# Latent attention on one core: where the next step's scores stand among this step's transposes

## The chip, the core and the metric

The kernel runs on one core of a Trainium2 chip. The metric is the device time of one execution, in microseconds (us). The engines are TensorE (PE for its matmuls and transposes, PEld for its weight loads), VectorE (DVE), ScalarE (ACT), GpSimd (POOL) and SyncE (SP); each works through its own list of instructions in the written order, and they wait for one another on semaphores.

## The reference, cut to what matters

The program is a two-layer hybrid block followed by a second, larger block. The change lies in the attention of the first block, which is swept in blocks of 128 queries:

```python
def block_attention(q, k, v):
    ...
    def one_block(qi):
        s = jnp.einsum('bqgrd,bkgd->bgrqk', qi, k).astype(jnp.float32) * scale
        p = jax.nn.softmax(s, axis=-1).astype(v.dtype)
        return jnp.einsum('bgrqk,bkgv->bqgrv', p, v)
...
    o_mla = block_attention(q_mla, jnp.concatenate([k_mla, k_mla_c], axis=1),
                            jnp.concatenate([v_mla, v_mla_c], axis=1))
...
    o_gqa = block_attention(q_gqa, jnp.concatenate([k_gqa, k_gqa_c], axis=1),
                            jnp.concatenate([v_gqa, v_gqa_c], axis=1))
```

There are 1024 queries and 1024 + 256 = 1280 keys. The six latent heads ("mla") have queries and keys of 64 + 32 = 96 entries; the six grouped heads ("gqa") of 64. Values have 64 entries. In the first layer the 256 context positions are queries too, over the 256 context keys alone. All is in 32-bit floats.

## The kernel before

**Steps.** `attention_steps` (L738) lists the attention of one layer as a sequence of steps. One step is a pair of heads (p = 0, 1, 2, the heads of a pair being s = 0 and s = 1) and one tile of 128 queries. First come the latent steps, then the grouped ones. A wide step has all 1280 keys; each pair has eight of them. In layer 0 each pair then has two context steps with 256 keys. So the latent half has 24 wide and 6 context steps in layer 0 and 24 wide steps in layer 1, and the grouped half has as many.

**What a step does.** Scores of head s go into slot s of PSUM (1536 columns each). VectorE takes their maximum (`top`, L931), ScalarE the exponential and its sum (`exp`, L902), which frees the slot. The 20 blocks of 128x128 probabilities of a wide step are then transposed by TensorE in five groups of four (`turn`, L854). Groups 0, 2 and 4 go into one PSUM bank, from which ScalarE copies them (L907); groups 1 and 3 go into a second bank, from which VectorE copies them (L935). A group waits until the copy of the group before it in its bank is done. The products with the values (`values`, L867, L871) then read the copies; they begin when the copy of group 3 is done and reach that of group 4 a little past half way. `mixed` (L950, L952) multiplies the result into the gate and frees the second bank.

**Who does what in which order.** The order is written out by hand, one function for each engine. TensorE works one step ahead: while it transposes the probabilities of step u, it also issues the scores of step u + 1. `score_chunks` cuts these into pieces of at most 512 columns. For a wide latent step they are six single runs, three for s = 0 (512, 512 and 256 columns) and then three for s = 1; every run appears as two MATMUL records in the trace. For a grouped step they are three pieces, each a pair of 64-row runs, one for each head. The runs of head s wait for the exponential of head s of step u (`prob`), since they write over its slot. The loop in which the pieces are placed is this one (L879 to L892):

```python
for u, step in enumerate(steps):
    ahead = score_chunks(steps[u + 1]) if u + 1 < len(steps) else []
    groups = turn_groups(step)
    first = len(ahead) if len(ahead) and steps[u + 1][0] == "gqa" else 0
    for i in range(first):
        scores(u + 1, ahead[i])
    for i in range(max(len(ahead) - first, len(groups))):
        if first + i < len(ahead):
            scores(u + 1, ahead[first + i])
        if i < len(groups):
            turn(u, i, groups[i])
    values(u, len(groups))
```

So ahead of a grouped step all its scores are issued first and then the five groups of transposes in a row; ahead of a latent step one run of scores and one group of transposes alternate, and the sixth run stands alone before `values`.

VectorE's order in step u is: `mixed` of step u - 1, the reciprocal sums and the two diagonals (`scales`, L940 and L943), copy of group 1, maximum of head 0 of step u + 1, copy of group 3, maximum of head 1. ScalarE's order is: copies of groups 0 and 2, exponential of head 0 of step u + 1, copy of group 4, exponential of head 1. Both are the same for latent and grouped steps. After the fourth tile of pairs 0 and 1, `pe_heads` (L772 to L783) projects the keys and queries of the next pair.

Of the kernel before, what the change touches and what calls it, by code (L numbers as in the profile page):

```python
# [271 lines left out]
def program(nc, io):  # L272
# [11 lines left out]
    def sb(at, n=1, p0=0, p1=P):  # L284

        if isinstance(at, int):
            return arena[p0:p1, at:at + n]
        return arena[p0:p1, bass.ds(at, n)]

    def ps(at, n, p0=0, p1=P):  # L290
        return psum[p0:p1, at:at + n]
# [88 lines left out]
    def con(name, n, p0=0, p1=P, off=0):  # L380
        return sb(CON_AT + CON[name] + off, n, p0, p1)
# [357 lines left out]
    def attention_steps(l):  # L739

        steps = []
        for kind in ("mla", "gqa"):
            for p in range(3):
                for tile in range(QT):
                    steps.append((kind, p, tile, 0, TC // P, p + 1 if kind == "mla" and p < 2 and tile == 3 else None))
                if l == 0:
                    steps += [(kind, p, QT + j, QT, C // P, None) for j in range(C // P)]
        return steps

    def score_chunks(step):  # L750

        wide = chunks(step[4] * P)
        if step[0] == "mla":
            return [[(s, c0, n)] for s in range(2) for c0, n in wide]
        return [[(s, c0, n) for s in range(2)] for c0, n in wide]

    def turn_groups(step):

        tiles = [(s, j) for s in range(2) for j in range(step[4])]
        return [tiles[i:i + 4] for i in range(0, len(tiles), 4)]  # L760

    def bank(g):
        return BANK7 if g % 2 else BANK6

    def pe_heads(t, l, p, prob):

        def w(i):
            return par("uqk", P, off=(5 * p + i) * P)
        if p:
            prob(0)  # L770
        for c0, n in chunks(TC):
            last = nc.tensor.matmul(ps(c0, n), lhsT=w(4), rhs=sb(CKV_AT + c0, n), start=True, stop=True)  # L772
        last.then_inc(proj_done[0].sem, 1)
        if p:
            prob(1)
        for c0, n in chunks(layer_shapes(l)):
            for k in range(2):
                last = nc.tensor.matmul(ps(SLOT + c0, n), lhsT=w(2 + k), rhs=sb(CQ_AT + k * TC + c0, n), start=k == 0, stop=k == 1)
        last.then_inc(proj_done[1].sem, 1)
        t.eng.wait_ge(prep_moved[0].sem, t.next(prep_moved[0]))  # L780
        for c0, n in chunks(layer_shapes(l)):
            for k in range(2):
                last = nc.tensor.matmul(ps(c0, n), lhsT=w(k), rhs=sb(CQ_AT + k * TC + c0, n), start=k == 0, stop=k == 1)  # L783
        last.then_inc(proj_done[0].sem, 1)
# [32 lines left out]
    def pe_attention(t, l):  # L817
        steps = attention_steps(l)
        seen = [0, 0]
        waiting = [False, False]  # L820

        def prob(s, u):

            if seen[s] < u + 1:
                seen[s] += 1
                t.eng.wait_ge(prob_ready[s].sem, t.next(prob_ready[s]))

        def scores(u, chunk):
            kind, p, tile, k0, nkt, _ = steps[u]
            for s, c0, n in chunk:  # L830
                if u:
                    prob(s, u - 1)
                if waiting[s]:
                    if s == 0:
                        t.eng.wait_ge(prep_moved[0].sem, t.next(prep_moved[0]))
                        if l == 0:
                            t.eng.wait_ge(prep_moved[1].sem, t.next(prep_moved[1]))
                    t.eng.wait_ge(q_turned[s].sem, t.next(q_turned[s]))
                    waiting[s] = False
                if kind == "mla":  # L840
                    q, keys = sb(QM_AT[2 * (p % 2) + s] + tile * P, P, 0, MQ), sb(KM_AT + (2 * (p % 2) + s) * TC + k0 * P + c0, n, 0, MQ)
                else:
                    r = (64 * s, 64 * s + 64)
                    q, keys = sb(GQ_AT + p * TC + tile * P, P, *r), sb(GK_AT + k0 * P + c0, n, *r)
                last = nc.tensor.matmul(ps(s * SLOT + c0, n), lhsT=q, rhs=keys, start=True, stop=True)  # L845
                if c0 + n == nkt * P:
                    last.then_inc(score_done[s].sem, 1)

        def turn(u, g, tiles):
            if g > 1 or (g == 1 and u):  # L850
                t.eng.wait_ge(turn_moved[g % 2].sem, t.next(turn_moved[g % 2]))
            for i, (s, j) in enumerate(tiles):
                prob(s, u)
                last = nc.tensor.transpose(ps(bank(g) + i * P, P), sb(P_AT + s * TC + j * P, P), con("ident", P))  # L854
            last.then_inc(turn_done[g % 2].sem, 1)

        def values(u, n_groups):
            kind, p, tile, k0, nkt, _ = steps[u]
            last_even = (n_groups - 1) // 2 * 2
            if n_groups > 1 or u:  # L860
                t.eng.wait_ge(turn_moved[1].sem, t.next(turn_moved[1]))
            for j in range(nkt):
                for s in range(2):
                    if s * nkt + j == last_even * 4 or (last_even == 0 and s == j == 0):
                        t.eng.wait_ge(turn_moved[0].sem, t.next(turn_moved[0]))
                    at = VM_AT + (k0 + j) * MH * MV + p * P if kind == "mla" else VG_AT + (k0 + j) * P
                    nc.tensor.matmul(ps(BANK7, P, 64 * s, 64 * s + 64), lhsT=sb(at + 64 * s, 64), rhs=sb(PT_AT + (s * nkt + j) * P, P),  # L867
                                     start=j == 0, stop=j == nkt - 1)
            t.eng.wait_ge(diag_ready.sem, t.next(diag_ready))
            for s in range(2):  # L870
                last = nc.tensor.matmul(ps(BANK7 + P, P, 64 * s, 64 * s + 64), lhsT=con("ones", 64), rhs=sb(DIAG_AT + s * P, P),  # L871
                                        start=True, stop=True)
            last.then_inc(mix_done.sem, 1)

        pe_heads(t, l, 0, None)
        waiting[:] = [True, True]
        for chunk in score_chunks(steps[0]):
            scores(0, chunk)
        for u, step in enumerate(steps):  # L879
            ahead = score_chunks(steps[u + 1]) if u + 1 < len(steps) else []  # L880
            groups = turn_groups(step)
            first = len(ahead) if len(ahead) and steps[u + 1][0] == "gqa" else 0
            for i in range(first):
                scores(u + 1, ahead[i])
            for i in range(max(len(ahead) - first, len(groups))):
# [5 lines that stand above are left out]
            if step[5]:  # L891
                pe_heads(t, l, step[5], lambda s: prob(s, u + 1))  # L892
                waiting[:] = [True, True]
        t.eng.wait_ge(turn_moved[1].sem, t.next(turn_moved[1]))
# [1089 lines left out]
    @block.tensor  # L1984
    def _(eng):
        t = Track(eng, "pe", pe_step, waited["pe"])
        pe_mod(t)
        barrier(t)
        for l in range(LAYERS):
            for step in (pe_norm, pe_project, pe_conv, pe_head_norms, pe_rope):  # L1990
                step(t, l)
                barrier(t)
            pe_attention(t, l)
            barrier(t)
            pe_outproj(t, l)
            barrier(t)
        second_block(t, 0)
# [237 lines left out]
```

## Time and profile before

| What | Value |
|---|---|
| Time before, median of 3 runs | 5162.65 us (5161.92 to 5162.77) |
| The profiled execution, its own time | 5162.26 us |
| Span of the profiled execution, first to last instruction | 5160.1 us |
| Mean granted TensorE clock over the span, as a share of full speed | 0.971 |
| Busy time of TensorE (matmuls and transposes) | 4816.8 us |
| Latent attention, layer 0 (634.77 to about 906 us) and layer 1 (1755.47 to about 1999 us) | 271 and 244 us |
| Grouped attention, layer 0 (905.46 to about 1150 us) and layer 1 (1998.76 to 2224 us) | 245 and 225 us |

All places in the trace are in us from the start of the span. A matmul's start is recorded and its end is modelled, so the distance from one start to the next says more about TensorE's pace than a duration does. The granted clock is given as a share of full speed: 1.00 is 2.4 GHz and 0.50 is 1.2 GHz.

### The profile page before, as it was taken

The numbers are of one execution on the slowest core, as the hardware profiler recorded it, in microseconds if no ns is written. First come the engines' busy times: TensorE is split into PE (matmuls) and PEld (weight loads), VectorE is DVE, ScalarE is ACT, GpSimd is POOL, SyncE is SP. The second block draws the span as 40 slices with busy tenths as digits, with TensorE's granted clock in tenths as the row PEclk, the third lists the DMA queues.
The fourth block names the chain that finished last, engine by engine and source line by source line (L and its number), as shares of the span: only waits on it lengthen the run. The fifth ranks groups of instructions, "written<-read, shape, count | busy, mean of one in ns | idle before, by whom it ended". The sixth has DMA issues, their size and how long they took to land. (4 is left out here: it accounts for less than half of the span.)

```text
span 5160.1 us, 48473 instructions
## 1 busy us (share of the span) xinstructions
PE 4816.8 (93%) x19686; PEld 2573.1 (50%) x19686; DVE 1850.4 (36%) x3372; ACT 1308.7 (25%) x2027; POOL 22.7 (0%) x45
## 2 busy tenths in 40 slices
PE   8899699889798799898999989999999999999996
PEld 2455366665443467743446664555544444444442
DVE  0016455550115555520794331333301432330124
ACT  1100544440201544411301421333300221110013
POOL 0000000000000000000000000000000000000000
PEclk9999799999899899999999999999999999999998
DMA  6000000002010000010011001000011222222221
GB/s 271 25 29 33 0 1 1 1 23 95 26 37 33 1 1 1 1 65 28 21 41 37 28 23 33 13 17 17 33 37 57 73 74 77 78 78 78 82 69 65
DMA packets 52302, 219.39 MB, mean 43 GB/s; under 512 B 5712, under 2 KB 5712, under 8 KB 49936
## 3 DMA queue, kind: packets, MB, share of 16 engines
q1 hardware_dynamic: 45504, 184.57, 10.6%
q0 software_dynamic: 6608, 32.11, 1.7%
q8 instruction: 141, 2.31, 0.2%
q14 instruction: 49, 0.40, 0.0%
HBM read 207.22 MB, written 9.44 MB: 42 GB/s over the span
## 5 line engine op out<-in xcount | busy, mean ns | idle before, releaser
L405 PE MATMUL psum<-arena 128*128 128x512 f32 (+1 forms) x3088 | 1223.8, 559 | 59.8 <-ACTq L389 43.7
L1714 PE MATMUL psum<-arena 128*128 128x512 f32 x2624 | 1142.0, 597 | 22.8 <-ACT arena L1785 16.0
L405 PEld LDWEIGHTS psum<-arena 128*128 128x128 f32 x3088 | 586.7, 190 | 695.1 <-issue 681.0
L1714 PEld LDWEIGHTS psum<-arena 128*128 128x128 f32 x2624 | 499.8, 191 | 661.7 <-issue 638.7
L845 PE MATMUL psum<-arena 64*128 64x512 f32 (+3 forms) x1200 | 407.7, 538 | 18.0 <-ACT arena L800 14.1
L931 DVE TENSOR_REDUCE arena<-psum 128x1 f32<-128x1280 f32 (+1 forms) x216 | 294.2, 1365 | 65.4 <-PE psum L845 65.4
L854 PE MATMUL psum<-arena 128*128 128x128 f32 x1968 | 293.0, 279 | 21.0 <-ACT arena L907 19.4
L854 PEld LDWEIGHTS psum<-arena 128*128 128x128 f32 x1968 | 226.7, 141 | 169.7 <-issue 112.7
L902 ACT ACTIVATE arena<-psum,arena 128x1280 f32<-128x1280 f32 (+1 forms) x216 | 266.1, 1232 | 140.7 <-DVE arena L931 136.5
L867 PE MATMUL psum<-arena 128*64 128x128 f32 x3936 | 241.1, 275 | 31.6 <-DVE arena L935 25.1
L907 ACT ACTIVATE arena<-psum 128x512 f32<-128x512 f32 x300 | 178.6, 595 | 336.5 <-PE psum L854 336.5
L867 PEld LDWEIGHTS psum<-arena 128*64 128x64 f32 x3936 | 215.2, 136 | 61.7 <-DVE arena L935 37.4
L1500 PE MATMUL psum<-arena 128*128 128x512 f32 x512 | 228.1, 598 | 1.6 <-DVEq L389 1.6
L1091 PE MATMUL psum<-arena 128*128 128x512 f32 x512 | 227.4, 599 | 0.0
L845 PEld LDWEIGHTS psum<-arena 96*128 96x128 f32 (+1 forms) x1200 | 186.9, 191 | 72.8 <-issue 32.5
L1871 DVE SCALAR_TENSOR_TENSOR arena<-psum,arena 128x511 f32<-128x511 f32 (+1 forms) x176 | 131.4, 747 | 199.6 <-ACT arena L1795 196.5
L935 DVE COPY arena<-psum 128x512 f32<-128x512 f32 x192 | 132.3, 689 | 194.9 <-PE psum L854 191.3
L1795 ACT ACTIVATE arena<-psum,arena 128x512 f32<-128x512 f32 x88 | 68.3, 776 | 488.1 <-PE psum L1714 488.0
L594 DVE SCALAR_TENSOR_TENSOR arena<-arena 128x1024 f32<-128x1024 f32 (+1 forms) x180 | 172.7, 1014 | 31.9 <-DVE arena L594 31.1
L425 PE MATMUL psum<-arena 128*128 128x512 f32 (+1 forms) x226 | 116.6, 679 | 58.3 <-ACT arena L436 58.3
L1158 DVE TENSOR_SCALAR_CACHE_REDUCE arena<-arena 128x384 f32<-128x384 f32 (+2 forms) x192 | 169.1, 944 | 1.1
L1091 PEld LDWEIGHTS psum<-arena 128*128 128x128 f32 x512 | 95.2, 190 | 124.8 <-issue 124.3
(234 smaller groups left out, 3809.3 us busy)
## 6 DMA issues: line engine op xcount, KB each, us to landing
arena<-stream SPq DMA_DIRECT2D x304, 512.0 KB, 3.4
arena<-mod_w SPq DMA_DIRECT2D x12, 2048.0 KB, 23.9
arena<-x POOLq DMA_DIRECT2D x16, 640.0 KB, 15.3
x_mid<-arena POOLq DMA_DIRECT2D x8, 640.0 KB, 3.4
arena<-x_mid POOLq DMA_DIRECT2D x8, 512.0 KB, 4.2
out<-arena POOLq DMA_DIRECT2D x2, 2048.0 KB, 7.5
arena<-par_a POOLq DMA_DIRECT2D x2, 1449.5 KB, 11.2
arena<-tables POOLq DMA_DIRECT2D x1, 1536.0 KB, 72.8
```

Source lines behind the costliest of these rows:

```text
L405: last = nc.tensor.matmul(ps(slot * SLOT + c0, n), lhsT=sb(w + k * P, P), rhs=rhs(k, c0, n), start=k == 0, stop=k == nk - 1)
L594: last = nc.vector.scalar_tensor_tensor(sb(acc, n), sb(i + (u + 1), n), sb(i * 2 + (PAR_AT + PA["dw"] + 2 + j), 1), sb(acc, n), ALU.mult, ...
L845: last = nc.tensor.matmul(ps(s * SLOT + c0, n), lhsT=q, rhs=keys, start=True, stop=True)
L854: last = nc.tensor.transpose(ps(bank(g) + i * P, P), sb(P_AT + s * TC + j * P, P), con("ident", P))
L867: nc.tensor.matmul(ps(BANK7, P, 64 * s, 64 * s + 64), lhsT=sb(at + 64 * s, 64), rhs=sb(PT_AT + (s * nkt + j) * P, P), start=j == 0, stop=j ...
L902: nc.scalar.activation(sb(P_AT + s * TC, n), ps(s * SLOT, n), ACT.Exp, bias=sb(MX_AT + s), accum_out=sb(SUM_AT + s)).then_inc(prob_ready[s ...
L907: nc.scalar.activation(sb(PT_AT + 4 * g * P, len(tiles) * P), ps(BANK6, len(tiles) * P), ACT.Copy).then_inc(turn_moved[0].sem, 1)
L931: nc.vector.tensor_reduce(sb(MX_AT + s), ps(s * SLOT, steps[u][4] * P), AX.X, ALU.max, negate=True).then_inc(top_ready[s].sem, 1)
L1091: last = nc.tensor.matmul(ps((b % 2) * 1024 + c0, w), lhsT=sb(W_AT + (g % 2) * 1024 + k * P, P), rhs=x_rhs(k, c0, w), start=k == 0, stop=k ...
L1158: last = nc.vector.tensor_scalar(sb(RELU_AT + mask_at(j) - mask_at(2), w), sb(mask_at(j), w), sb(TRIAL + n), None, ALU.is_ge, ALU.add, acc ...
L1500: last = nc.tensor.matmul(ps(bank, 512), lhsT=sb(W_AT + (g % 2) * 1024 + k * P, P), rhs=x_rhs(k, half * 512, 512), start=k == 0, stop=k == ...
L1714: last = nc.tensor.matmul(ps(tail_bank(q), HALF), lhsT=sb(W_AT + (n % 2) * 1024 + k * P, P), rhs=rhs(k), start=start and k == 0, stop=stop ...
```

## The change

`first`, the number of pieces that are issued ahead of the loop that alternates, becomes the number of all pieces, for latent as for grouped steps. Nothing else is edited; the lists of VectorE, ScalarE, GpSimd and SyncE are unchanged.

```diff
         for u, step in enumerate(steps):
             ahead = score_chunks(steps[u + 1]) if u + 1 < len(steps) else []
             groups = turn_groups(step)
-            first = len(ahead) if len(ahead) and steps[u + 1][0] == "gqa" else 0
+            first = len(ahead)
             for i in range(first):
                 scores(u + 1, ahead[i])
             for i in range(max(len(ahead) - first, len(groups))):
```

In a wide latent step TensorE's list was: run, group 0, run, group 1, run, group 2, run, group 3, run, group 4, run, values. It becomes: six runs, groups 0 to 4, values. With context steps there are two runs in place of six, or one group in place of five.

## Rows read from the trace of the kernel before

**Rows 1.** Page, parts 1 and 5: TensorE's busy time; all score runs of both kinds.

```profile
PE 4816.8 (93%) x19686; PEld 2573.1 (50%) x19686; DVE 1850.4 (36%) x3372; ACT 1308.7 (25%) x2027; POOL 22.7 (0%) x45
...
L845 PE MATMUL psum<-arena 64*128 64x512 f32 (+3 forms) x1200 | 407.7, 538 | 18.0 <-ACT arena L800 14.1
```

**Rows 2.** Timeline, PE, one wide latent step: start, us, line [idle before].

```profile
710.70 1.13 PE L845 MATMUL psum<-arena 96*128 96x512 f32 x2
...
711.67 0.60 PE L854 MATMUL psum<-arena 128*128 128x128 f32 x4
712.10 1.02 PE L845 MATMUL psum<-arena 96*128 96x512 f32 x2
712.97 0.60 PE L854 MATMUL psum<-arena 128*128 128x128 f32 x4
...
716.88 0.60 PE L845 MATMUL psum<-arena 96*128 96x256 f32 x2
...
717.40 2.42 PE L867 MATMUL psum<-arena 128*64 128x128 f32 x40
...
719.97 0.70 PE L845 MATMUL psum<-arena 96*128 96x256 f32 x2
```

**Rows 3.** Timeline, PE, one wide grouped step, where scores come first.

```profile
921.12 2.68 PE L845 MATMUL psum<-arena 64*128 64x512 f32 x12
923.73 1.09 PE L854 MATMUL psum<-arena 128*128 128x128 f32 x8
925.07 1.19 PE L854 MATMUL psum<-arena 128*128 128x128 f32 x8 [0.25 <-ACT arena L907]
926.42 0.66 PE L854 MATMUL psum<-arena 128*128 128x128 f32 x4 [0.16 <-ACT arena L907]
927.60 2.44 PE L867 MATMUL psum<-arena 128*64 128x128 f32 x40 [0.53 <-DVE arena L935]
...
930.18 2.68 PE L845 MATMUL psum<-arena 64*128 64x512 f32 x12
```

**Rows 4.** Timeline, ACT and DVE, around the transposes of that grouped step.

```profile
924.86 0.69 DVE L935 COPY arena<-psum 128x512 f32<-128x512 f32 x1 [2.43 <-PE psum L854]
...
925.47 1.48 DVE L931 TENSOR_REDUCE arena<-psum 128x1 f32<-128x1280 f32 x1
...
926.86 0.68 DVE L935 COPY arena<-psum 128x512 f32<-128x512 f32 x1
...
928.98 1.33 ACT L902 ACTIVATE arena<-psum,arena 128x1280 f32<-128x1280 f32 x1
```

**Rows 5.** Timeline, PE, last latent step of layer 1, ahead of a grouped step.

```profile
2001.64 1.09 PE L854 MATMUL psum<-arena 128*128 128x128 f32 x8
...
2005.52 2.43 PE L867 MATMUL psum<-arena 128*64 128x128 f32 x40 [0.53 <-DVE arena L935]
```

**Rows 6.** Timeline, PE, context steps: latent, then grouped.

```profile
726.78 0.70 PE L845 MATMUL psum<-arena 96*128 96x256 f32 x2
...
729.51 1.13 PE L845 MATMUL psum<-arena 96*128 96x512 f32 x2
...
735.41 1.13 PE L845 MATMUL psum<-arena 96*128 96x512 f32 x2
...
982.95 0.66 PE L854 MATMUL psum<-arena 128*128 128x128 f32 x4
...
985.19 2.43 PE L845 MATMUL psum<-arena 64*128 64x512 f32 x12
987.55 0.66 PE L854 MATMUL psum<-arena 128*128 128x128 f32 x4
...
990.64 5.15 PE L845 MATMUL psum<-arena 64*128 64x512 f32 x12 [0.78 <-ACT arena L902]
```

**Rows 7.** Windows: three wide latent steps, then seven grouped ones; PEclk is the granted clock.

```profile
692.15:719.97 27.82, 27.82 (x228) 19.68 (x228) 15.09 (x22) 13.19 (x20) 0.00 (x0) 1.00 0.01 1
912.31:975.52 63.21, 56.68 (x530) 44.56 (x530) 36.04 (x61) 31.40 (x48) 0.00 (x0) 1.00 0.01 1
```

## The prediction

> **What bounds the kernel now.** I read the page first: TensorE is busy for 93% of the span [rows 1], so any step in which TensorE has no gap can only be made longer by a new order, unless the order itself costs time. Then I read TensorE's timeline through one latent step, by distances from start to start [rows 2]. The step repeats every 719.97 - 710.70 = 9.27 us. A 512-column run takes 0.87 us (712.10 to 712.97), a group of four transposes 0.43 us (711.67 to 712.10), and the next thing always starts when the one before it ends; no row of the step names a releaser. The reader should see that each group of transposes is followed by a run of scores, and that this run is what TensorE does while the group is copied out of PSUM. From the first run to the values it is 717.40 - 710.70 = 6.70 us, and the values with the sums behind them take 719.97 - 717.40 = 2.57 us. The step is bounded by TensorE's own work.
>
> Third, I looked for a place where the new order already stands, and there are two. Grouped steps issue all scores first. There the five groups of transposes stand in a row, and from the first transpose to the first value it is 927.60 - 923.73 = 3.87 us [rows 3]. And the last latent step of layer 1 is followed by a grouped one, so its own transposes already stand in a row: 2005.52 - 2001.64 = 3.88 us [rows 5]. The work in this stretch is five groups, 5 x 0.435 = 2.17 us (a group streams the 512 columns of a run in half its 0.87 us, and the 0.43 us of the row agrees). The other 1.70 us is waiting.
>
> The chain inside it is in VectorE's rows [rows 4]. Groups 0 and 1 run at once. Group 2 needs ScalarE's copy of group 0 (start 925.07, released by L907 [rows 3]). Group 1 is copied from 924.86. Then VectorE, in its written order, takes the maximum of the next step's head 0, 1.48 us from 925.47, and only then copies group 3, from 926.86 to 927.54; the values start at 927.60, released by that copy. So three VectorE operations in a row, 2.7 us, set the length of the stretch after group 1.
>
> **The change part by part.** No instruction is added or removed; six runs change place on TensorE's list alone. None of them issues a DMA and none is moved past one; SP's and POOL's lists are untouched. No wait is added either, but the existing waits of groups 2, 3 and 4 and of the values lose what ran in front of them. What is queued behind a waiting group is the rest of the groups, the values and the next step's scores; VectorE and ScalarE wait for these in turn, and they have time to spare.
>
> *Wide step to wide step.* The scores alone now take 6.70 - 2.17 = 4.53 us. Of this, 0.09 us is the change from the last run to the values (717.40 - 716.88 = 0.52 us for a 256-column run, whose half share of 0.87 us is 0.43 us); the transposes' stretch already contains such a change. So 4.44 us. Then 3.87 us for the transposes in a row, then 930.18 - 927.60 = 2.58 us for values and sums [rows 3]. The new step is 4.44 + 3.87 + 2.58 = 10.89 us, against 9.27 us: +1.62 us.
>
> I take the 3.87 us over to latent steps because what sets it is the same in both: the copies have the same shapes and the three VectorE operations the same order. It is also 3.88 us where the transposes are a latent step's [rows 5]. From below, the price is the idle time that the rows name, 0.25 + 0.16 + 0.53 = 0.94 us [rows 3]; from above, the 1.70 us of waiting, since no more than that was covered. Two waits could be new. The first runs of head 1 wait for head 1's exponential of the step before. It starts at 928.98, takes 1.33 us and so ends at 930.31, 0.13 us after the next scores begin at 930.18 [rows 3, 4]; in a latent step head 1's runs come 0.97 + 0.87 + 0.43 = 2.27 us after that beginning, so this wait is hidden by head 0's runs. Group 1 waits for `mixed` of the step before, which VectorE does within the first 4.44 us of scores. Both cost nothing; without that cover, each would be a few tenths, and I put it at 0.3 us, twice what the rows give.
>
> How many: layer 0 has 7 such passages in each of three pairs, layer 1 has 23 in its 24 steps, so 44. The count of score records bears out the steps: 96 wide steps with 12 records and 12 context steps with 4 are 1200 [rows 1]. 44 x 1.62 = 71.3 us. Four of these passages stand ahead of `pe_heads`; its first projection waits for the exponentials, whose end moves as far as the values' end does, so they cost the same 1.62 us.
>
> *Wide step to context step, three times.* Only one run moves ahead of group 0. The maximum between VectorE's two copies is then over 256 columns, not 1280, so its chain is short. I take 0; the bound above is a full 1.62 us each, 4.9 us.
>
> *Context to context, three times.* Now 729.51 - 726.78 = 2.73 us [rows 6]. After: two runs (0.53 + 0.43 us), then the grouped context step's distance from its transposes to the next scores, 985.19 - 982.95 = 2.24 us. Sum 3.20 us, +0.47 us each, 1.4 us.
>
> *Context to wide, twice.* Now 735.41 - 729.51 = 5.90 us [rows 6]. After: 4.44 us of scores, then 990.64 - 987.55 = 3.09 us, in which the copy, the exponential of head 0 and the wait for it stand in a row. Sum 7.53 us, +1.63 us each, 3.3 us. The grouped rows also show the twelve records after such a wait taking 5.15 us in place of 2.68 us, at half clock, so up to 2 x 2.5 = 5 us more; with 4.44 us of dense scores before the wait I take 0 and keep 5 us for the range.
>
> *Sum.* 71.3 + 1.4 + 3.3 = 76.0 us. The profiled execution took 5162.26 us, 2.16 us more than its span, and stands 0.39 us under the median; the steps follow one another on TensorE and nothing after them can give the time back, so I add the sum to the median: 5162.65 + 76 = 5238.7 us, +1.5%.
>
> **The rivals.** *The batch pays (not slower).* One mechanism: switching between scores and transposes costs TensorE time, and six runs in one batch save it. The ideal step is 5 runs of 512 columns' worth, 4.35 us, plus 2.17 and 2.57 us, 9.09 us, so it can gain 0.18 us a step, 44 x 0.18 = 8 us: 5155 us. It decides only if the transposes in a row take less than about 2.2 us from first transpose to first value; rows 3 and 5 say 3.87 and 3.88 us. The Trainium skill, Perfetto Trace Analysis, Matmul Optimizations, speaks for this rival: it asks that matmuls run back to back in batches, because the engine scales its power with its use. The granted clock is already 1.00 with the runs interleaved [rows 7], so here the rule has no clock to win.
>
> *The waits are shorter than in grouped steps.* If only the idle time that the rows name is lost, it is 44 x 0.94 + 4.7 = 46 us: 5209 us. Against it: start-to-start distances are measured, the ends are modelled.
>
> *The next exponential is late after all.* 0.3 us more a step is 44 x 0.3 = 13 us: 5252 us. Against it: head 0's runs stand in front.
>
> *The clock falls.* The row of transposes and waits, 3.87 us, lets TensorE's clock drop to the lower level, and the six runs after it go at half speed: 4.4 us more a step, 44 x 4.4 = 194 us, about 5432 us. Half-speed scores exist in this trace after a context step's wait [rows 6]. Against it: seven grouped steps with the same stretch run at 1.00 [rows 7]. The Trainium skill, TensorE: Matmul & The Clock Gate, Part 4, speaks for this rival, as it says that transposes do not count as busy for the clock; the grouped steps do not bear it out.
>
> *The edit does nothing.* `first` was 0 for all of these steps, so the order surely changes; only a cover that I don't see could leave the time as it is: 5163 us.
>
> **How the numbers follow.** Forecast 0.83, shorter waits 0.05, late exponential 0.05, clock 0.03, batch pays 0.02, nothing 0.02. The predicted time is the forecast's, 5238.5 us. Its own bounds are the context terms (+5 and +5 us) and 0.2 us a step in the transposes' stretch (9 us) downwards. The range from 5226 to 5253 us takes in the late exponential and leaves out about 1.2 in 10. About 0.2% (10 us) is what a measurement of this kernel can tell from no change: the batch's 8 us lies within it, so it is shared between faster (0.02) and same (0.02), with nothing; all else is slower, 0.96.
>
> **What would show it.** In the changed kernel's timeline a wide latent step should repeat every 10.9 us: about 4.4 us of scores without a gap, groups 0 and 1 together, waits for L907 ahead of groups 2 and 4 and one for L935 ahead of the values, 3.9 us from first transpose to first value. VectorE should start the next maximum right after the copy of group 1, and the waits of values for L935, absent in wide latent steps now, should show about 44 times at some 0.5 us. The granted clock should stay at 1.00. Wrong would be: a stretch shorter than 3.5 us, score runs of 1.7 us in place of 0.87 us, or a wait for L902 ahead of head 1's runs.

## The result and the profile after

The changed kernel takes 5238.43 us (median of 4 runs, 5236.15 to 5238.79) against 5162.46 us before (median of 4): the ratio is 1.0147, 95% interval 1.0132 to 1.0162. The profiled execution takes 5238.09 us with a span of 5235.9 us, 75.8 us longer than the span before.

First, where the time went. These are windows over the two latent halves, layer 0 and layer 1; the columns are the window and its length, TensorE's busy time with its instruction count, the granted clock, DMA's busy share and its GB/s. Before:

```profile
634.77:905.47 270.70, 262.09 (x1989) 0.99 0.00 1
...
1755.47:1998.76 243.29, 238.13 (x1805) 0.99 0.00 1
```

After:

```profile
634.63:939.90 305.27, 274.04 (x1989) 0.99 0.00 1
...
1789.46:2073.22 283.76, 257.16 (x1805) 0.98 0.00 1
```

The latent halves grow by 34.57 and 40.47 us, 75.0 of the 75.8 us. The same windows over the grouped halves give 245.73 and 225.12 us after, 245.86 and 225.41 us before: nothing happens there. The instruction counts are the same. Of the 75 us, TensorE's busy time takes 31 us and idle time the other 44 us.

Next, one wide latent step on TensorE's timeline after the change, which answers to [rows 2]:

```profile
709.43 4.58 PE L845 MATMUL psum<-arena 96*128 96x512 f32 x12
...
713.84 1.04 PE L854 MATMUL psum<-arena 128*128 128x128 f32 x8
...
715.13 1.19 PE L854 MATMUL psum<-arena 128*128 128x128 f32 x8 [0.25 <-ACT arena L907]
...
716.47 0.66 PE L854 MATMUL psum<-arena 128*128 128x128 f32 x4 [0.16 <-ACT arena L907]
...
717.66 2.43 PE L867 MATMUL psum<-arena 128*64 128x128 f32 x40 [0.53 <-DVE arena L935]
...
720.24 0.70 PE L845 MATMUL psum<-arena 96*128 96x512 f32 x1
```

From start to start: scores 713.84 - 709.43 = 4.41 us, transposes 717.66 - 713.84 = 3.82 us, values and sums 2.58 us, the step 10.81 us in place of 9.27 us. The reader should see that the three waits, in brackets at the ends of the lines, are new to a wide latent step that another one follows, and that they are those of the grouped step [rows 3]. VectorE in the same step, which answers to [rows 4]:

```profile
714.92 0.69 DVE L935 COPY arena<-psum 128x512 f32<-128x512 f32 x1 [4.17 <-PE psum L854]
...
715.52 1.48 DVE L931 TENSOR_REDUCE arena<-psum 128x1 f32<-128x1280 f32 x1
...
716.92 0.68 DVE L935 COPY arena<-psum 128x512 f32<-128x512 f32 x1
```

VectorE stands idle for 4.17 us under the scores, and then copy 1, the maximum and copy 3 follow one another from 714.92 to 717.60, while TensorE has only groups 2, 3 and 4 to do. The values start 0.06 us after copy 3 ends.

The list of TensorE's waits (what waited, for whom, us in total, times, longest) counts these. Before, then after:

```profile
PE psum L867 <- DVE arena L935: 25.1, 49, 0.5
PE psum L854 <- ACT arena L907: 19.4, 95, 0.3
```

```profile
PE psum L867 <- DVE arena L935: 47.3, 90, 0.5
...
PE psum L854 <- ACT arena L907: 38.2, 189, 0.3
```

The waits before belong almost all to grouped steps. The list grows by 41 waits of the values for copy 3 and by 94 of groups 2 and 4 for ScalarE's copies. Each of the 44 wide steps ahead of a wide one has one of the first and two of the second, as predicted; the three wide steps ahead of a context step lose the wait for copy 3 that they had before and gain two of the others each. The named idle time grows by 22.2 + 18.8 = 41 us only, though the steps lose 68 us: a wait is counted from a matmul's modelled end, so part of it is booked as busy. The distances from start to start carry the whole.

### The profile page after: what moved, and what is told of

It is laid out like the page before. It is cut to its first block and busy times, and to the rows that moved or that the text cites. A ratio compares the mean times of both kernels' runs of the same rounds, so it can differ in the third digit from the quotient of the medians.

```text
span 5235.9 us, 48473 instructions
## 1 busy us (share of the span) xinstructions
PE 4848.0 (93%) x19686; PEld 2582.1 (49%) x19686; DVE 1842.7 (35%) x3372; ACT 1306.3 (25%) x2027; POOL 22.7 (0%) x45
## 5 line engine op out<-in xcount | busy, mean ns | idle before, releaser
L405 PEld LDWEIGHTS psum<-arena 128*128 128x128 f32 x3088 | 585.7, 190 | 696.4 <-issue 682.0
L1714 PEld LDWEIGHTS psum<-arena 128*128 128x128 f32 x2624 | 498.1, 190 | 661.3 <-issue 638.3
L845 PE MATMUL psum<-arena 64*128 64x512 f32 (+3 forms) x1200 | 373.9, 541 | 19.3 <-ACT arena L800 14.1
L845 PEld LDWEIGHTS psum<-arena 96*128 96x128 f32 (+1 forms) x1200 | 206.1, 192 | 165.8 <-issue 121.0
L902 ACT ACTIVATE arena<-psum,arena 128x1280 f32<-128x1280 f32 (+1 forms) x216 | 265.9, 1232 | 77.2 <-DVE arena L931 69.1
L854 PEld LDWEIGHTS psum<-arena 128*128 128x128 f32 x1968 | 211.9, 140 | 119.0 <-ACT arena L907 83.6
L1091 PEld LDWEIGHTS psum<-arena 128*128 128x128 f32 x512 | 94.9, 189 | 124.5 <-issue 124.0
```

Source lines behind the costliest of these rows:

```text
L405: last = nc.tensor.matmul(ps(slot * SLOT + c0, n), lhsT=sb(w + k * P, P), rhs=rhs(k, c0, n), start=k == 0, stop=k == nk - 1)
L902: nc.scalar.activation(sb(P_AT + s * TC, n), ps(s * SLOT, n), ACT.Exp, bias=sb(MX_AT + s), accum_out=sb(SUM_AT + s)).then_inc(prob_ready[s ...
L1091: last = nc.tensor.matmul(ps((b % 2) * 1024 + c0, w), lhsT=sb(W_AT + (g % 2) * 1024 + k * P, P), rhs=x_rhs(k, c0, w), start=k == 0, stop=k ...
L1714: last = nc.tensor.matmul(ps(tail_bank(q), HALF), lhsT=sb(W_AT + (n % 2) * 1024 + k * P, P), rhs=rhs(k), start=start and k == 0, stop=stop ...
```

## The experiments

The theory: the values of a step cannot start before copy 1, the next maximum and copy 3 have run one after another on VectorE, about 2.95 us after group 1 is transposed. Before the change TensorE had score runs to do for longer than that; after it, it has not. The rivals: each group without a run behind it costs its share; ScalarE's copies set the length; the batch of six runs itself costs.

**How many runs ahead.** One, two or three of the six latent runs are put ahead of the alternating loop, in the kernel before (here two):

```diff
-            first = len(ahead) if len(ahead) and steps[u + 1][0] == "gqa" else 0
+            first = len(ahead) if len(ahead) and steps[u + 1][0] == "gqa" else min(2, len(ahead))
```

> The kernel before, but one of the six latent runs, not none, ahead of the loop that alternates: two runs stand before group 0 and group 4 has no run behind it. Theory (VectorE's chain copy 1, maximum, copy 3 sets the values' start, about 2.95 us after group 1 ends, and costs only what TensorE's own 6.70 us no longer cover): group 1 ends 3.13 us into the step, the chain would allow values at 6.08 us, TensorE gets there at 6.70 us, so the wide step stays at 9.27 us; context to context +0.43 us three times; 5162 to 5168 us. Rival (each group that has no run behind it costs its fifth of the 1.54 us, 0.31 us): one group, 44 x 0.31 = 14 us, 5176 us.

> As the one before with two of the six runs ahead. Theory: group 1 ends at 4.00 us, values at 6.95 to 7.0 us in place of 6.70 us, so 9.57 us a step, 44 x 0.30 = 13 us plus 1 us for context steps: about 5177 us. Rival (0.31 us for each of two groups without a run behind it): 5162.5 + 27 = 5190 us.

> As before with three of the six runs ahead. Theory: group 1 ends at 4.87 us, values at 7.82 us, 10.39 us a step, 44 x 1.12 = 49 us plus 1 us: about 5213 us, two thirds of the whole change's loss. Rival (0.31 us for each of three groups): 5162.5 + 41 = 5204 us.

Measured: one run ahead 5162.34 us, ratio 1.0001 (0.9992 to 1.0011); two 5182.72 us, 1.0042 (1.0027 to 1.0056); three 5216.18 us, 1.0105 (1.0089 to 1.0122). With one run ahead the step repeats every 9.27 us, which two starts of the values show (between them, group 3):

```profile
705.74 2.42 PE L867 MATMUL psum<-arena 128*64 128x128 f32 x40
...
713.61 0.60 PE L854 MATMUL psum<-arena 128*128 128x128 f32 x4
...
715.01 2.42 PE L867 MATMUL psum<-arena 128*64 128x128 f32 x40
```

With two, the step takes 713.91 - 704.23 = 9.68 us (groups 3 and 4 are one line, and VectorE's copy 3 is below it):

```profile
704.23 2.42 PE L845 MATMUL psum<-arena 96*128 96x512 f32 x6
...
709.96 1.08 PE L854 MATMUL psum<-arena 128*128 128x128 f32 x8
...
710.60 0.69 DVE L935 COPY arena<-psum 128x512 f32<-128x512 f32 x1
...
711.34 2.42 PE L867 MATMUL psum<-arena 128*64 128x128 f32 x40 [0.31 <-DVE arena L935]
...
713.91 2.42 PE L845 MATMUL psum<-arena 96*128 96x512 f32 x6
```

With three, 720.36 - 709.97 = 10.39 us, the number that the theory gave:

```profile
709.97 3.28 PE L845 MATMUL psum<-arena 96*128 96x512 f32 x8
...
714.39 0.60 PE L854 MATMUL psum<-arena 128*128 128x128 f32 x4
...
717.77 2.44 PE L867 MATMUL psum<-arena 128*64 128x128 f32 x40 [0.56 <-DVE arena L935]
...
720.36 1.99 PE L845 MATMUL psum<-arena 96*128 96x512 f32 x4
```

Group 1 ends at 714.39 + 0.44 = 714.83 here, and the values start 2.94 us later; in the fully changed kernel it is 713.84 + 0.87 = 714.71 and 2.95 us. The cost has a threshold, not a share for each group: the first run moved is free, 44 x 0.41 = 18 us come with the second, and the third already brings 44 x 1.12 = 49 us of the full 68 us. The rival's 5176 us for one run is outside the interval. For two and three runs the totals are 6 and 3 us above the theory's and not the rival's either (5190 and 5204 us); each of these two traces loses, behind the projections between pairs, 3.4 us more to scores at the lower clock than the trace before.

For two runs the step is 0.11 us longer than the theory gave, and there it is another chain that binds. Copy 3 starts 0.64 us after its group is issued (709.96 to 710.60). Copy 1 takes the same 0.64 us behind group 1 in the changed kernel, with VectorE idle before it (713.84 + 0.44 = 714.28 to 714.92). So copy 3 waits here for group 3 and not for the maximum. From group 3 to the values it is 1.38 us (709.96 to 711.34), and only group 4, 0.43 us, stands between. With one run ahead the same stretch is 1.40 us (713.61 to 715.01): the first run is free with 0.02 us to spare, not with the 0.62 us that the theory left. Two chains end in the values, then: copy, maximum, copy, 2.95 us after group 1 ends, which binds with three runs ahead and with six; and group 3's own copy, 1.38 us after that group is issued, which binds with two.

**A shorter maximum.** In the changed kernel, the maximum of a wide latent step is taken over 256 of the 1280 keys; the softmax then has another shift, and that part of the computation is changed.

```diff
-            nc.vector.tensor_reduce(sb(MX_AT + s), ps(s * SLOT, steps[u][4] * P), AX.X, ALU.max, negate=True)...
+            nc.vector.tensor_reduce(sb(MX_AT + s), ps(s * SLOT, 2 * P if steps[u][0] == "mla" else steps[u][4] * P), AX.X, ALU.max, negate=True)...
```

> The changed kernel with the maximum of wide latent steps taken over the first 256 of the 1280 keys only (a smaller shift in the exponential; this part of the computation is changed). It shortens VectorE's operation between copies 1 and 3 from 1.48 to 0.41 us. Theory (that chain sets the transposes' stretch): the stretch falls from 3.82 us to the 3.26 us that it has ahead of a context step, where the same maximum is short: 44 x 0.56 = 25 us less, about 5214 us. Rival (ScalarE's copies of groups 0 and 2, which release groups 2 and 4, set it): no change, 5238 us.

Measured: 5206.12 us, 32 us under the changed kernel, ratio to before 1.0085 (1.0068 to 1.0102). TensorE's timeline with VectorE's maximum and copy 3:

```profile
706.46 4.57 PE L845 MATMUL psum<-arena 96*128 96x512 f32 x12
...
710.87 1.04 PE L854 MATMUL psum<-arena 128*128 128x128 f32 x8
...
712.56 0.41 DVE L931 TENSOR_REDUCE arena<-psum 128x1 f32<-128x256 f32 x1
...
713.39 0.69 DVE L935 COPY arena<-psum 128x512 f32<-128x512 f32 x1 [0.42 <-PE psum L854]
...
714.14 2.42 PE L867 MATMUL psum<-arena 128*64 128x128 f32 x40
...
716.71 4.58 PE L845 MATMUL psum<-arena 96*128 96x512 f32 x12
```

The stretch is 714.14 - 710.87 = 3.27 us, as expected, and the step 10.25 us: 0.56 us less, 44 x 0.56 = 25 us. ScalarE's copies and the waits for them are still there, so they did not set the 3.82 us. But the stretch is still 1.1 us longer than its 2.17 us of transposes: copy 3 now waits 0.42 us for group 3, and group 3 stands behind group 2's wait for ScalarE's copy of group 0, 0.25 us in this trace too. The maximum accounts for about a third of the loss, not for all of it. The other 7 us are not of this stretch. Of them, 1.7 us go to a batch of scores at the lower clock that the changed kernel's trace has and this one has not, and 2.3 us lie between the two layers' attention, where the edit changes nothing; the rest was not separated.

**Copies ahead of maximum and exponential.** In the changed kernel VectorE's list is reordered ahead of latent steps, and ScalarE's likewise (copy 4 ahead of head 0's exponential):

```diff
-            if u + 1 < len(steps):
+            late = u + 1 < len(steps) and steps[u + 1][0] == "mla"
+            if u + 1 < len(steps) and not late:
                 top(u + 1, 0)
             if len(groups) > 3:
                 move(3, groups[3])
+            if late:
+                top(u + 1, 0)
```

> The changed kernel with VectorE's copy of group 3 ahead of head 0's maximum, and ScalarE's copy of group 4 ahead of head 0's exponential, where the next step is a latent one. Theory (the stretch is set by copy 1, maximum, copy 3): the stretch falls from 3.82 to about 3.26 us, but the maximum and so the exponential of head 0 come later, and the next scores of head 0 wait for it, 0.2 to 0.4 us: 44 x (0.56 - 0.3) = 11 us less, 5220 to 5232 us, with a wait for L902 ahead of the scores. Rival (ScalarE's copies set the stretch): the stretch stays, and the later exponential only costs, above 5238 us.

Measured: 5223.79 us, 1.0120 (1.0103 to 1.0137), 15 us under the changed kernel.

```profile
709.83 4.58 PE L845 MATMUL psum<-arena 96*128 96x512 f32 x12 [0.21 <-ACT arena L902]
...
714.24 1.04 PE L854 MATMUL psum<-arena 128*128 128x128 f32 x8
...
717.50 2.42 PE L867 MATMUL psum<-arena 128*64 128x128 f32 x40
...
720.35 4.14 PE L845 MATMUL psum<-arena 96*128 96x512 f32 x10 [0.20 <-ACT arena L902]
```

The stretch is 3.26 us without the maximum inside it, and the values no longer wait for copy 3. But the step is 10.52 us, not 10.25: the exponential is late now, and the next scores wait for it. Half of the gain goes into the new wait.

**The batch kept whole, two groups ahead of it.** In the changed kernel groups 0 and 1 of latent steps are issued ahead of the six runs:

```diff
+            early = min(2, len(groups)) if len(groups) > 1 and len(ahead) and steps[u + 1][0] in ("mla",) else 0
+            for i in range(early):
+                turn(u, i, groups[i])
             for i in range(first):
                 scores(u + 1, ahead[i])
...
-                if i < len(groups):
+                if early <= i < len(groups):
                     turn(u, i, groups[i])
```

> The changed kernel with groups 0 and 1 ahead of the six runs, which stay in one batch; groups 2 to 4 behind them, in latent steps alone. Theory (what costs is that the copies have nothing in front of them): copies 0 and 1 and the maximum now run under the scores; only copy 3 is left, values at 7.1 to 7.4 us, 9.7 to 10.0 us a step against 9.27 us, so 44 x 0.43 to 44 x 0.73 us and 3.5 us for context steps: 5185 to 5198 us. Rival (the batch of six runs itself costs, by pace or clock): near 5238 us.

Measured: 5190.35 us, 1.0055 (1.0038 to 1.0071).

```profile
703.53 1.44 PE L854 MATMUL psum<-arena 128*128 128x128 f32 x8
...
704.80 4.47 PE L845 MATMUL psum<-arena 96*128 96x512 f32 x12
...
709.11 1.04 PE L854 MATMUL psum<-arena 128*128 128x128 f32 x8
...
710.99 2.43 PE L867 MATMUL psum<-arena 128*64 128x128 f32 x40
...
713.57 1.44 PE L854 MATMUL psum<-arena 128*128 128x128 f32 x8
```

The step is 10.04 us. The six runs stand in one batch as in the changed kernel, and take 4.31 us; 44 x (10.81 - 10.04) = 34 us of the loss are gone all the same. The batch costs nothing by itself. The whole kernel is 48 us faster than the changed one; the four steps that hold the projections between pairs, from sums to sums, fall from 98.4 to 88.2 us, which is 7 us more than the 0.77 us a step, partly because scores run there at the lower clock in the changed kernel's trace, and the rest was not separated. What is left against 9.27 us is copy 2 and copy 3, which still have nothing in front of them, and groups 0 and 1, which take 1.27 us in place of 0.87 us; that fits group 1 waiting for `mixed`, which holds its bank until 704.26.

**The reverse in the grouped steps.** In the kernel before, `first` is set to 0 for all steps, so that grouped scores stand between the groups too.

> The reverse of the change: the kernel before with the grouped steps' scores between the groups too. Theory: in a wide grouped step group 1 ends near 3.0 us in place of 3.5 us after the scores begin, the chain of 2.95 us then allows values near 5.9 us in place of 6.48 us; the next scores wait about 0.2 us more for head 1's exponential; 0.3 to 0.5 us less in some 45 steps, 15 to 22 us less than before: 5140 to 5148 us. Rival (grouped steps gain nothing, as pairs of 64-row runs and transposes disturb one another): 5162 us or more.

Measured: 5165.07 us, 1.0006 (0.9997 to 1.0016). The theory's gain didn't come.

```profile
951.47 1.39 PE L845 MATMUL psum<-arena 64*128 64x512 f32 x4
...
952.79 0.66 PE L854 MATMUL psum<-arena 128*128 128x128 f32 x4
953.38 1.13 PE L845 MATMUL psum<-arena 64*128 64x512 f32 x4
954.44 0.66 PE L854 MATMUL psum<-arena 128*128 128x128 f32 x4
955.02 0.70 PE L845 MATMUL psum<-arena 64*128 64x256 f32 x4
...
957.90 2.44 PE L867 MATMUL psum<-arena 128*64 128x128 f32 x40 [0.24 <-DVE arena L935]
```

The chain holds: values start 957.90 - 955.02 = 2.88 us after group 1 ends. But group 1 ends 3.55 us into the step, not 3.0 us as I had worked out: beside paired 64-row runs a group takes 0.59 us in place of 0.43 us (952.79 to 953.38), and a 512-column pair 1.06 us or more. The rival was right for this step, which is 0.05 us shorter than before (9.02 us). The whole is 3 us longer because the three wide steps behind context steps, from sums to sums, take 44.3 us in place of 36.2 us: in the first of them the scores wait 2.22 us for the exponential, and the granted clock then falls to 0.50 (996 to 999 us).

**Two groups early in the grouped steps.** The edit of the batch experiment in the kernel before, for `("gqa",)`.

> The kernel before with groups 0 and 1 ahead of the three score pieces in grouped steps, groups 2 to 4 behind them. Theory: copies 0 and 1 run under the scores, head 0's maximum starts when the scores end, 3.5 us into the step, copy 3 follows it, values near 5.95 us in place of 6.48 us: 0.5 us less in some 45 steps, 5138 to 5145 us. Rival (the exponentials, not the copies, set the grouped step): 5162 us.

Measured: 5129.69 us, 0.9936 (0.9920 to 0.9953), 8 us below the range that was expected. The step falls from 9.07 us to 8.54 us:

```profile
945.66 1.43 PE L854 MATMUL psum<-arena 128*128 128x128 f32 x8
...
954.20 1.43 PE L854 MATMUL psum<-arena 128*128 128x128 f32 x8
```

That is 22 us in 42 steps. The expectation left out the three wide steps behind context steps, which fall from 36.2 to 27.4 us: in the first of them the scores run at a granted clock of 1.00 (987.15 to 989.85 us), before at 0.66 (990.64 to 995.72 us).

**A version that beats both.** The kernel before with the wide grouped step in another order, VectorE's copy 3 ahead of the maximum there and ScalarE's copy 4 ahead of the exponential, as in the reordering above:

```diff
+            if len(groups) > 4 and len(ahead) == 3 and steps[u + 1][0] == "gqa":
+                order = ["t0", "t1", "s0", "t2", "t3", "s1", "s2", "t4"]
```

> The kernel before with grouped steps in the order group 0, group 1, score piece 0, groups 2 and 3, pieces 1 and 2, group 4, values; VectorE copies group 3 ahead of head 0's maximum and ScalarE copies group 4 ahead of head 0's exponential there. Theory (a copy costs only what nothing on TensorE covers): after the last score only group 4 is left, values follow 0.6 us after it, and the step is 8.2 to 8.4 us in place of 9.07 us (8.54 us with two groups early): 5114 to 5124 us. Rival (going back and forth between paired 64-row runs and transposes costs TensorE about 0.15 us at each change, as the grouped steps with scores between the groups showed, and the later maximum makes the next scores wait): 5130 us or more.

Measured: 5117.33 us, 0.9913 (0.9896 to 0.9929), 45 us under the kernel before and 121 us under the changed one. The step is 8.10 us, and the values wait for nothing:

```profile
950.98 1.43 PE L854 MATMUL psum<-arena 128*128 128x128 f32 x8
...
956.51 2.42 PE L867 MATMUL psum<-arena 128*64 128x128 f32 x40
...
959.08 1.44 PE L854 MATMUL psum<-arena 128*128 128x128 f32 x8
```

## Why the prediction was right

The forecast, 5238.5 us (0.2 us under its own sum), is within 0.1 us of the median. The mechanism is shown; that the sum is so close is partly luck, since three of its terms are off and cancel.

*Wide to wide.* Predicted 10.89 us a step, measured 10.81 us; 44 x 1.54 = 67.8 us in place of 71.3 us. The mis-sized terms are the stretch of transposes, 3.82 us in place of 3.87 us, and the scores, 4.41 us in place of 4.44 us. The price from above, all of the waiting, was the right one to take, and the named idle time was not a price.

*Both waits taken as nothing.* Of the 44 passages only the first of each layer has scores that wait for L902: 0.73 us in layer 0, where there was none before, and 0.88 us in layer 1, as before. No group in a wide step waits for `mixed`. In the other passages the runs of head 0 do cover head 1's exponential.

*Context steps.* Predicted 4.7 us, measured 3.5 us. Three starts of scores after the change:

```profile
737.86 1.13 PE L845 MATMUL psum<-arena 96*128 96x256 f32 x4
...
741.02 4.58 PE L845 MATMUL psum<-arena 96*128 96x512 f32 x12
...
748.03 4.57 PE L845 MATMUL psum<-arena 96*128 96x512 f32 x12 [0.34 <-ACT arena L902]
```

Context to context takes 3.16 us (+0.43 us, predicted +0.47 us). Context to wide takes 7.01 us, +1.11 us in place of +1.63 us: the wait for the exponential is 0.34 us, where the grouped step that I took over waits 0.78 us [rows 6]. My reading of the scores behind that wait as "at half clock" was too strong: their granted clock is 0.66 (990.64 to 995.72 us), so the clock is only part of the 2.5 us that they lose. Wide to context takes 6.81 us (731.05 to 737.86), as before: nothing, as predicted.

*The clock.* I let it cost nothing. By the two profiled executions it cost about 3.4 us, in another place than the one that I had bounded. A window of the changed kernel, in layer 1, behind the projections for the next pair:

```profile
1851.29:1859.00 7.71, 7.71 (x12) 0.56 0.00 0
```

The six runs there take 7.8 us in place of 4.41 us, at a granted clock of 0.56, which is the lower level but for a short part. Ahead of them TensorE waited 2.14 us for ScalarE's L800. A second such batch stands at 1952.60. They cost 3.39 and 1.69 us; the trace before has one of the same kind at 786.09, 1.68 us. The experiments' traces have them behind other projections (three of these four places with two runs ahead, one with the shorter maximum), so how much of the 3.4 us belongs to the change is not shown. Scores at half pace, which I had named as a sign of being wrong, do show, then, but in two batches of 44, and neither behind a row of transposes.

*The sum.* 67.8 + 3.5 + 3.4 us, 0.4 us at the first step of layer 0 and 0.7 us outside the latent halves give 75.8 us, the growth of the span.

*The rivals.* The batch pays next to nothing: six runs take 4.41 us in the changed kernel against the 4.53 us between the groups [rows 2], of which the prediction gives 0.09 us to the change to the values, so a batch gives back 0.1 us a step or less, and the waits take 1.65 us. That the clock falls in the row of transposes is not borne out: in each of the 44 stretches from the first transpose to the first value the granted clock is 1.00. For the one shown above (all engines' busy times, then clock, DMA share, GB/s):

```profile
713.84:717.66 3.82, 2.89 (x22) 2.06 (x20) 2.74 (x4) 1.81 (x3) 0.00 (x0) 1.00 0.00 0
```

The Trainium skill, TensorE: Matmul & The Clock Gate, Part 4, says that the upper clock level does not engage for transposes; 44 stretches of 3.82 us here, with transposes and waits alone, leave the clock at its upper level. The longest such stretch here is 3.88 us [rows 5], so what a longer one would do is not shown. The Trainium skill, Perfetto Trace Analysis, Optimizing Tensor Performance, asks that matmul groups rotate through PSUM banks so that the copy out of one overlaps the next group's matmuls. The trace agrees and adds a limit: with two banks and nothing else to issue, 3.82 us pass for 2.17 us of transposes.

What stays open: why the clock is at its lower level behind some projections and not behind others (before and after have six each), and the last 3 us of the experiment with the shorter maximum.

## What to carry to other kernels

Independent matmuls are worth most between a producer and the step that waits for its result; issued ahead of both, they are spent. Work out every chain that ends in the wait (here copy, maximum, copy, 2.95 us after group 1 ends, and group 3's own copy, 1.38 us after group 3 is issued) and put as much independent work after the start of each as it is long: here one run could be moved for nothing, the second cost 18 us, all six 68 us. And where another stage of the same kernel already runs in the order that is proposed, read the price there, from start to start, not from the idle times.

## What the runs showed of the hardware that I had not expected

Groups of transposes between paired 64-row score runs take 0.59 us in place of 0.43 us, while between single 96-row runs they take 0.43 us [rows 2]; so alternating is free for one kind of step and costs about 0.7 us for the other (4.19 us for three score pieces and two groups, 951.47 to 955.66, against 2.61 + 0.87 us in a row [rows 3]). And a wait of only 2.14 us behind the projections is followed, in some places, by score runs at the lower clock level for most of 7.8 us (granted clock 0.56), while two longer waits of the same trace, 2.56 us ahead of 698.61 and 2.57 us ahead of 804.86, are followed by six runs at full pace, 4.42 and 4.41 us.
